# The meta block of the value products as two short passes, in both attention layers

### Which function is being tuned?

```python
def fox_core(q, k, v, fq, fk, mask):
    decay = jnp.swapaxes(fq, 1, 2)[:, :, :, None] - jnp.swapaxes(fk, 1, 2)[:, :, None, :]
    logits = jnp.einsum('bqhd,bkhd->bhqk', q, k).astype(jnp.float32) * (A_HEAD_DIM ** -0.5) + decay
    logits = jnp.where(mask, logits, NEG)
    p = jax.nn.softmax(logits, axis=-1).astype(v.dtype)
    return jnp.einsum('bhqk,bkhd->bqhd', p, v)

def mla_core(q_nope, q_rope, k_nope, k_rope, v, mask):
    ...
    p = jax.nn.softmax(logits, axis=-1).astype(v.dtype)
    return jnp.einsum('bhqk,bkhv->bqhv', p, v)
```

### What does the change do?

In block 0 only the 16 meta rows carry weight. The scaled row is written by VectorE from block 1 on, and ScalarE writes block 0 itself: it reads the 16 columns of the meta keys, scales them, and writes them into two places, columns 16 to 31 and 48 to 63. Turned, these are two copies of the same 16 rows, 32 rows apart. The values of block 0 stand beside them: the high part in rows 0 to 31, the low part in rows 32 to 63. One matmul of 64 rows then gives hi x hi and lo x hi, and one of 32 rows hi x lo, where three of 128 rows stood. The high part of the values of block 0 takes two ScalarE instructions; in FoX its low part moves from GpSimd to VectorE. The copy and the low part of the turned blocks stay as they were. FoX:

```diff
@@ -65,6 +65,15 @@
 GROUPS = [(range(0, 4), 0, SMALL + 3 * P), (range(4, 8), SMALL + 3 * P, 4 * P), (range(8, 9), SMALL + 7 * P, P)]
 S9W = (PAST + SMALL) // 2
 TURNS_ALL, TURNS_FIRST, TURNS_LAST = slice(0, 3), slice(0, 2), slice(2, 3)
+
+META_ROWS, THIRDS = slice(KEY_META - 16, P), slice(0, 96)
+QUARTER = [slice(32 * n, 32 * n + 32) for n in range(4)]
+
+
+def meta_columns(row, first, n):
+
+    return row[:, 32 * first:32 * (first + n)].rearrange("p (a b) -> p a b", b=32)[:, :, 16:32]
+
 
 
 def tile_cols(t):
@@ -714,12 +724,12 @@
             def turn_probs(h, i, groups):
                 n = 8 * h + i
                 pe.wait_ge(probs_ready, n + 1)
-                if n == 0:
-                    pe.wait_ge(zeroed, 1)
                 for g, blocks in list(enumerate(prob_groups(i)))[groups]:
                     b = turn.bank((h, i, g))
                     turn_bank_free((h, i, g))
                     for s, k in enumerate(blocks):
+                        if k == 0:
+                            pe.wait_ge(meta_ready, n + 1)
                         last = pe.transpose(PT[b][:, P * s:P * s + P], rows[n % 3][:, P * k:P * k + P], ident[:, :])
                     last.then_inc(turn_full[b], 1)
 
@@ -730,8 +740,11 @@
                 pe.wait_ge(out_ready, out_use(h, j))
                 cols = slice(DH * (h % 2), DH * (h % 2) + DH)
                 odd, last = slice(P, 2 * P), 2 * j + 2
-                three_pass(pe, O[:, 0:2 * P], [(value_hi[:, k, cols], value_lo[:, k, cols], pT_hi[:, k, :], pT_lo[:, k, :])
-                                               for k in range(last - 1)], stop=False)
+                pe.matmul(O[:, 0:2 * P], value_hi[0:64, 0, cols], pT_hi[0:64, 0, :], start=True, stop=False)
+                pe.matmul(O[:, 0:2 * P], value_hi[QUARTER[0], 0, cols], pT_lo[QUARTER[0], 0, :], start=False, stop=False)
+                if j:
+                    three_pass(pe, O[:, 0:2 * P], [(value_hi[:, k, cols], value_lo[:, k, cols], pT_hi[:, k, :], pT_lo[:, k, :])
+                                                   for k in range(1, last - 1)], start=False, stop=False)
                 three_pass(pe, O[:, odd], [(value_hi[:, last, cols], value_lo[:, last, cols], pT_hi[:, last, odd], pT_lo[:, last, odd])],
                            start=False, stop=False)
                 three_pass(pe, O[:, 0:2 * P], [(value_hi[:, last - 1, cols], value_lo[:, last - 1, cols], pT_hi[:, last - 1, :], pT_lo[:, last - 1, :])],
@@ -877,7 +890,12 @@
                 use = ("V", p, t)
                 b, nth = proj.bank(use), proj.nth(use)
                 act.wait_ge(proj_full[b], nth + 1)
-                act.activation(value_hi[:, t, :], PJ[b][:, 0:2 * DH], ACT.Copy, scale=rms_rows[:, t:t + 1]).then_inc(value_rounded, 1)
+                if t:
+                    act.activation(value_hi[:, t, :], PJ[b][:, 0:2 * DH], ACT.Copy, scale=rms_rows[:, t:t + 1]).then_inc(value_rounded, 1)
+                else:
+                    for part in (QUARTER[0],):
+                        act.activation(value_hi[part, 0, :], PJ[b][META_ROWS, 0:2 * DH], ACT.Copy, scale=rms_rows[META_ROWS, 0:1])
+                    act.activation(value_hi[META_ROWS, 0, :], PJ[b][META_ROWS, 0:2 * DH], ACT.Copy, scale=rms_rows[META_ROWS, 0:1]).then_inc(value_rounded, 1)
 
             def split_keys(h):
                 if h:
@@ -911,6 +929,14 @@
                 row = rows[n % 3][:, first:first + used]
                 act.activation(row, row, ACT.Exp, scale=-1.0, bias=neg_max[:, n % 4:n % 4 + 1],
                                accum_out=row_sum[:, n % 4:n % 4 + 1]).then_inc(exp_done, 1)
+
+            def meta_copies(h, i):
+                n = 8 * h + i
+                act.wait_ge(inv_done, n + 1)
+                if n == 0:
+                    act.wait_ge(zeroed, 1)
+                act.activation(meta_columns(rows[n % 3], 0, 2), meta_columns(rows[n % 3], 3, 1).to_broadcast([P, 2, 16]), ACT.Copy,
+                               scale=row_inv[:, n % 4:n % 4 + 1]).then_inc(meta_ready, 1)
 
             def small_exp(h):
                 act.wait_ge(s_max_done, h + 1)
@@ -1026,9 +1053,11 @@
                         turn_probs(h, i, TURNS_FIRST)
                     if i < 7:
                         exp(h, i + 1)
+                        meta_copies(h, i + 1)
                     elif h + 1 < HEADS:
                         exp(h + 1, 0)
                         small_exp(h + 1)
+                        meta_copies(h + 1, 0)
                     for use in fill:
                         if use[0] == "V":
                             value_block(use[1], use[2])
@@ -1117,6 +1146,9 @@
                     dve.wait_ge(value_stored[t % RING], 16 * ring_use(p, t))
                     dve.wait_ge(value_split, v - (RING if t > RING else RING + 1) + 1)
                 dst = value_32[t % RING] if t else value_first
+                if t == 0:
+                    dve.scalar_tensor_tensor(out=value_hi[QUARTER[1], 0, :], in0=PJ[b][META_ROWS, 0:2 * DH], scalar=rms_rows[META_ROWS, 0:1],
+                                             in1=value_hi[META_ROWS, 0, :].bitcast(F32), op0=ALU.mult, op1=ALU.subtract).then_inc(value_split, 1)
                 if p == 0:
                     dve.scalar_tensor_tensor(out=f[:, t, :], in0=PJ[b][:, 2 * DH:VW], scalar=rms_rows[:, t:t + 1], in1=b_f[:, :],
                                              op0=ALU.mult, op1=ALU.add)
@@ -1153,7 +1185,7 @@
                 dve.wait_ge(exp_done, n + 1)
                 dve.reciprocal(row_inv[:, n % 4:n % 4 + 1], row_sum[:, n % 4:n % 4 + 1]).then_inc(inv_done, 1)
                 dve.wait_ge(inv_done, n + 1)
-                row = rows[n % 3][:, first:first + used]
+                row = rows[n % 3][:, P:first + used]
                 dve.tensor_scalar(row, row, row_inv[:, n % 4:n % 4 + 1], None, ALU.mult).then_inc(probs_ready, 1)
 
             def small_max(h):
@@ -1414,9 +1446,9 @@
 
             def low_values(p, t):
                 v = value_order.at[("V", p, t)]
-                pool.wait_ge(value_taken, v + 1)
-                src = value_32[t % RING] if t else value_first
-                pool.tensor_tensor(value_lo[:, t, :], src[:, :], value_hi[:, t, :].bitcast(F32), ALU.subtract).then_inc(value_split, 1)
+                if t:
+                    pool.wait_ge(value_taken, v + 1)
+                    pool.tensor_tensor(value_lo[:, t, :], value_32[t % RING][:, :], value_hi[:, t, :].bitcast(F32), ALU.subtract).then_inc(value_split, 1)
 
             def split_mix(fb):
                 pool.wait_ge(w_loaded[fb % 2], 16 * (fb // 2) + 16)
```

`meta_copies` is called after each `exp` of the prompt rows, the first ones of a layer too. The MLA layer has the same edits of `turn_probs`, `values`, `meta_copies` and `rescale` (with two row buffers, `probs`); what differs there:

```diff
@@ -2712,7 +2748,12 @@
             def value_block(p, t):
                 b, nth = proj.bank(("V", p, t)), proj.nth(("V", p, t))
                 act.wait_ge(proj_full[b], nth + 1)
-                act.activation(value_hi[:, t, :], PJ[b][:, 0:2 * DH], ACT.Copy).then_inc(proj_rounded, 1)
+                if t:
+                    act.activation(value_hi[:, t, :], PJ[b][:, 0:2 * DH], ACT.Copy).then_inc(proj_rounded, 1)
+                else:
+                    for part in (QUARTER[0],):
+                        act.activation(value_hi[part, 0, :], PJ[b][META_ROWS, 0:2 * DH], ACT.Copy)
+                    act.activation(value_hi[META_ROWS, 0, :], PJ[b][META_ROWS, 0:2 * DH], ACT.Copy).then_inc(proj_rounded, 1)
 
             def gate_chunk(h, c):
                 b, nth = proj.bank(("G", h, c)), proj.nth(("G", h, c))
@@ -2835,7 +2887,11 @@
                 use = ("V", p, t)
                 b = proj.bank(use)
                 dve.wait_ge(proj_rounded, rounded.at[use] + 1)
-                dve.tensor_tensor(value_lo[:, t, :], PJ[b][:, 0:2 * DH], value_hi[:, t, :].bitcast(F32), ALU.subtract).then_inc(proj_free[b], 1)
+                if t:
+                    dve.tensor_tensor(value_lo[:, t, :], PJ[b][:, 0:2 * DH], value_hi[:, t, :].bitcast(F32), ALU.subtract).then_inc(proj_free[b], 1)
+                    return
+                dve.tensor_tensor(value_hi[QUARTER[1], 0, :], PJ[b][META_ROWS, 0:2 * DH], value_hi[META_ROWS, 0, :].bitcast(F32),
+                                  ALU.subtract).then_inc(proj_free[b], 1)
 
             def gate_take(h, c):
                 b, nth = proj.bank(("G", h, c)), proj.nth(("G", h, c))
@@ -3052,9 +3108,9 @@
             scale_gate(1)
             pool.wait_ge(s_scores_full, 2)
             load_rope(1)
-            split_gate(1)
             pool.wait_ge(s_turn_full, 3)
             pool.memset(probs[1][:, 0:KEY_META], 0.0).then_inc(zeroed, 1)
+            split_gate(1)
             for h in range(1, HEADS):
                 if h % 2 and h + 1 < HEADS:
                     split_values((h + 1) // 2)
```

(18 more changed lines are left out.)

### What does the profiler show before the change?

How to read it: one execution, slowest core, us unless ns; L and a number is a source line. 1 busy time by engine, 2 the same in 40 slices (tenths; PEclk the granted TensorE clock), 3 DMA queues, 4 the chain that set the end, 5 groups by cost and what they waited for, 6 DMA issues and landing times. The chain is left out here.

```text
span 1309.3 us, 21542 instructions
## 1 busy us (share of the span) xinstructions
PE 1276.4 (97%) x8582; PEld 1239.5 (95%) x8582; DVE 707.1 (54%) x1386; ACT 441.8 (34%) x866; POOL 504.2 (39%) x543
## 2 busy tenths in 40 slices
PE   8999999999999999999999999899999999999997
PEld 8999999999999999989999999789999999998997
DVE  7457463456345443565334388456666666567145
ACT  7324232223222222343114332234443444336211
POOL 0344433525172426153665756412121222137422
PEclk9999999999999999999999999999999999999998
DMA  7231222222131211033423138912212211114412
GB/s 249 70 111 46 80 69 81 74 61 78 53 98 49 86 58 61 26 154 125 169 73 115 53 87 281 279 27 68 59 31 66 76 51 47 51 57 167 166 53 84
DMA packets 55507, 120.66 MB, mean 92 GB/s; under 512 B 12512, under 2 KB 30432, under 8 KB 55152
## 3 DMA queue, kind: packets, MB, share of 16 engines
q1 hardware_dynamic: 52400, 109.88, 25.6%
q0 software_dynamic: 2432, 8.78, 2.5%
q10 hardware_dynamic: 576, 0.63, 0.1%
HBM read 80.57 MB, written 35.89 MB: 89 GB/s over the span
## 5 line engine op out<-in xcount | busy, mean ns | idle before, releaser
L85 PE MATMUL psum<-act,fox_slot_hi 128*128 128x358 f32 (+1 forms) x552 | 183.4, 332 | 2.3 <-DVE act L1057 2.3
L86 PE MATMUL psum<-act,fox_slot_hi 128*128 128x358 f32 (+1 forms) x552 | 180.1, 326 | 0.0
L87 PE MATMUL psum<-act,fox_slot_lo 128*128 128x358 f32 (+1 forms) x552 | 180.0, 326 | 0.0
L1398 POOL TENSOR_SCALAR fox_rows<-fox_f_keys,fox_f_query 128x144 f32<-128x144 f32 (+3 forms) x64 | 51.4, 802 | 185.6 <-PE psum L723 182.4
L85 PEld LDWEIGHTS psum<-act,fox_slot_hi 128*128 128x128 f32 x552 | 104.2, 189 | 3.2 <-issue 3.0
L86 PEld LDWEIGHTS psum<-act,fox_slot_hi 128*128 128x128 f32 x552 | 104.2, 189 | 0.0
L87 PEld LDWEIGHTS psum<-act,fox_slot_lo 128*128 128x128 f32 x552 | 104.1, 189 | 0.0
L912 ACT ACTIVATE fox_rows<-fox_rows,fox_neg_max 128x144 f32<-128x144 f32 (+3 forms) x64 | 50.6, 791 | 103.2 <-DVE fox_neg_max L1147 102.3
L934 ACT ACTIVATE fox_pT_hi<-psum 128x512 fp32r<-128x512 f32 (+3 forms) x112 | 52.3, 504 | 92.9 <-PE psum L723 92.7
L85 PE MATMUL psum<-fox_slot_hi,act 128*128 128x256 f32 (+1 forms) x288 | 81.1, 282 | 0.0
L87 PE MATMUL psum<-fox_slot_hi,act 128*128 128x256 f32 (+1 forms) x288 | 81.0, 281 | 0.0
(11 more groups left out here) (417 smaller groups left out, 3937.2 us busy)
## 6 DMA issues: line engine op xcount, KB each, us to landing
out<-fox_key SPq DMA_DIRECT2D x8, 536.0 KB, 2.7
mix_resid<-in_xT SPq DMA_DIRECT2D x8, 536.0 KB, 3.9
resid_b<-mix_resid SPq DMA_DIRECT2D x8, 536.0 KB, 2.9
q_nope<-mla_nope SPq DMA_DIRECT2D x8, 536.0 KB, 4.9
mla_query<-q_nope SPq DMA_DIRECT2D x8, 536.0 KB, 3.9
mla_end_y<-resid_b SPq DMA_DIRECT2D x8, 536.0 KB, 5.9
fox_f_keys<-f_cum SPq DMA_DIRECT2D x8, 520.0 KB, 4.4
fox_stage<-in_fox_wg SPq DMA_DIRECT2D x8, 512.0 KB, 3.7
```

Of the source, the lines that this page charges most:

```text
L85: pe.matmul(out, lh, rh, start=start and k == 0, stop=False)
L86: pe.matmul(out, lh, rl, start=False, stop=False)
L87: last = pe.matmul(out, ll, rh, start=False, stop=stop and k == n - 1)
L1398: chain(pool.tensor_scalar(row[:, KEY_META:KEY_META + live], f_keys[h % 2][:, 0:live], 1.0, f_query[:, i + 1, h:h + 1], ALU.mult, ALU.add))
```

### What were the times without the change?

| what | before |
|---|---|
| time, three runs | 1309.05, 1309.5, 1312.43 us; median 1309.5 |
| span of the profiled execution | 1309.3 us |
| PEld (weight loads) busy | 1239.5 us, 95%, 8582 instructions |
| DVE (VectorE) busy | 707.1 us, 54% |
| ACT (ScalarE) busy | 441.8 us, 34%, 866 instructions |
| POOL (GpSimd) busy | 504.2 us, 39% |

### Faster or slower?

Change in run time: +2.5%.

| | before | with the change |
|---|---|---|
| median | 1310.97 us (1309.05 to 1313.44, 4 runs) | 1344.3 us (1342.24 to 1348.99, 4 runs) |
| ratio to before, 95% interval | 1 | 1.0254 (1.0231 to 1.0277) |
| span of the profiled execution (its own time) | 1309.3 us | 1344.5 us (1346.3 us) |

What follows compares the result with a forecast made beforehand. TensorE was taken to bound both attention stages, busy 1276.4 of 1309.3 us. Terms -7.7 (dropped matmuls) + 2.1 (head changes) + 1.0 (allowance) = -4.6 us gave 1304.9 us, 8 times in 10 between 1301.0 and 1310.5 us.

Steps and rivals of the forecast that it cites:

- The step that failed: In block 0 of each values call, passes of 64 and 32 rows were taken to cost the same, their columns being unchanged.
- The gain from dropping 64 matmuls: One 256-column matmul fewer in each of 64 values calls, at 0.12 us: 7.7 us off TensorE's own stream.
- the seven head changes of MLA: There ScalarE's copies wait for VectorE's reciprocal, delaying the turned block's low part: some 0.3 us a head, 2.1 us.
- 2.1 + 1.0 = 3.1 us: Added time: 2.1 us at MLA head changes, 1 us left for each layer's first step and the second value copy.
- The strongest way to the other side: Copies ahead of the turn copies hold TensorE 0.2 us at all 64 even steps, both layers: +12.8 - 7.7 us; no own chance.

### Why was the prediction wrong?

It forecast 1304.9 us, faster by about 0.5%; measured were 1344.3 us beside 1311.0 us of before, outside its range of 1301.0 to 1310.5 us.

**The main cause.** The passes over the meta block have 64 and 32 rows and stand between matmuls of 128 rows, so each call of `values` changes the number of rows three times. Each change costs TensorE 0.18 us, and the trace after shows the weights of the next matmul not being loaded while the one before it runs: their loads start together with their own matmuls, where in a running stream they start 0.11 to 0.16 us ahead, and the idle time of the weight loads rises from 69.8 to 103.4 us. Two layers x 8 heads x 4 calls x 3 changes x 0.184 us = 35 us. With the same two passes widened to 128 rows, and all of ScalarE's copies still there, the kernel took 1310.9 us: 33 us less.

**The step that failed** is that the passes of 64 and 32 rows would cost the same as any other, "since their columns are unchanged". For a matmul among its like this is true: in the kernel before with block 0 cut to 64 rows, the third 64-row matmul started 0.11 us after the second. It is false for the first one after a change of rows, and in this kernel every short matmul was one. The prediction took the pace of a stream of equal matmuls, 0.12 us, for the price of any matmul of 256 columns.

The trace of before had a hint that the prediction did not use. Outside the prompt's value products it holds a few 32-row matmuls, for the sample rows, and this is what follows them (timeline of TensorE of the kernel before):

```profile
860.79 0.69 PE L2611 MATMUL psum<-mla_probsT_s,mla_own_nat 32*128 32x256 f32 x2
861.41 0.39 PE L85 MATMUL psum<-mla_vw_hi,mla_c_hi 128*128 128x256 f32 x1
861.63 0.28 PE L86 MATMUL psum<-mla_vw_lo,mla_c_hi 128*128 128x256 f32 x1
861.75 0.28 PE L87 MATMUL psum<-mla_vw_hi,mla_c_lo 128*128 128x256 f32 x1
```

The first 128-row matmul behind them is shown 0.39 us long, and the next starts 0.22 us later instead of 0.12: the two numbers that the change then brought into every call (0.38 and 0.22 us). That place alone would not have settled it, for the kind of the numbers changes there too.

The Trainium skill, "TensorEngine Tiling (Array Packing)", section "Key Properties", says that changing the tiling mode, and not just the tile, drains TensorE. In its section "Available Configurations" it lists 64 and 32 rows as modes apart from 128. Read together, the two agree with the runs, which put a price on a change here, 0.18 us; the prediction used neither. That the weight load itself goes by columns and not by rows, as the Trainium skill, "TensorE: Matmul & The Clock Gate", section "LDWEIGHTS (loading the stationary operand)", has it, agrees as well: 0.18 us for 64 rows and for 32, 0.19 us for 128.

**What held.** The gain from dropping 64 matmuls was forecast at 7.7 us. With both passes on 128 rows the calls take 136.3 - 128.7 = 7.6 us less, from the first start of a call to the first start behind it, and without ScalarE's copies the kernel took 1302.4 us beside 1311.2 us. The prediction also had ScalarE's copies hold TensorE at the seven head changes of MLA, by 0.3 us each, 2.1 us in all, for the low part of the last turned block. They do: after the change TensorE is shown idle there 7 times, 2.3 us in all. By the distance between starts it is somewhat more, 0.61 us with the copies on 128 rows against 0.15 us before, or 3.2 us in all.

**What was too small.** All that ScalarE's copies cost was put at 2.1 + 1.0 = 3.1 us. Taking them out of the kernel with 128-row passes brought 1310.9 - 1302.4 = 8.5 us, by ratios 0.9997 against 0.993. In the pair of profiles, which differ by 9.3 us, 3.3 us can be named as the copies' price: the distances ahead of the last call of an MLA head come to 4.5 us with the copies and 1.2 us without. Another 3.1 us are one wait of TensorE between the layers, for a low part that GpSimd makes behind a DMA. The kernel before shows this wait as well (3.0 us), without any copy, so that the copies cause it isn't shown. The other 3 us or so lie mostly in the turns of both layers and ahead of the scores in FoX, and what each microsecond hangs on stays open. So even without a change of rows the change would not have been faster: copies and saving cancel (0.998 to 1.0013).

**The strongest way to the other side**, as the prediction had it, was ScalarE's copies, at 1314.6 us. They did hold TensorE, but they are not what made the kernel 33 us slower: the kernel before with short rows in block 0, without any copy, took 1333.7 us.

### What carries over to other kernels?

In this kernel a matmul that uses fewer rows cost no less than a full one among its like (0.11 us against 0.12 us), and a change of the number of rows in the stream cost more than the matmul that it was to save: 0.18 us for each change against 0.12 us for a matmul of 256 columns. Pad a short block with zeros to the rows of its neighbours, or put short matmuls of one height together (as in the kernel before with block 0 cut to 64 rows, where three of them paid for two changes). And where one engine works in order, a small copy that waits for another engine's result can cost by what stands behind it in the list, and not by its own 0.32 us: at a head change of MLA, some 0.45 us of TensorE's time.

### What did the runs show that was not expected?

- A change of the number of rows costs 0.18 us whichever way it goes and at any of these heights: 128 to 64 to 32 to 128 (0.184 each), and 128 to 64 to 128 (0.181 and 0.185). About half of it falls on the start of the first matmul of the new height and half on the start of the one behind it: with a second pass of 64 rows, 0.21 and 0.22 us, where 0.12 us is the pace.
- The cost does not show as idle time of the matmuls. TensorE's busy time rose by 33.6 us, and its list of waits names no part of it, because the matmuls' shown lengths cover the gaps. It shows in the distance between starts, and in the weight loads: they start together with their matmuls, and their idle time rose by 33.6 us, from 5% to 8% of the span.
- More rows can be faster: the second pass widened from 32 to 64 rows took the kernel from 1344.3 to 1330.6 us.
- Not tried: whether it is the late load alone that costs the time, or an emptying of TensorE that also makes the load late. Not tried either: whether another group of rows of the same number (rows 64 to 127 after rows 0 to 63) costs the same as a change of the number.
